# Statistics of an RMS norm: squares added in pairs on GpSimd, four ones-matrix products per block in place of eight, one product group later

## The edit

For 15 of the 28 norm blocks, (0, 1), (1, 1) and (1, 0) with four blocks each and "final" with its first three, the squares are written in 32 bits into a ring of three buffers, and GpSimd adds those of two chunks into one bf16 buffer. TensorE then makes four statistics products for the block. Within the third part they stand behind the group `fo == 2`, before behind `fo == 1`, and the root and the pieces of scaling and modulation shift with them. GpSimd's order of work changes: it waits for squares and adds them between its loads, and the clearing of the key and query buffers and some loads of the token mixing come behind the sums of the last block.

```diff
             def stats(tag, tb):
                 b = bank(ALLB, "rms", tag, tb)
+                if in_pairs(tag, tb):
+                    for p in range(4):
+                        on.wait_ge(*point("sqp", tag, tb, p))
+                        names = [("sq_read", tag, tb, p)] + ([("filled", "rms", tag, tb)] if p == 3 else [])
+                        e.matmul(PS(b), lhsT=onesm[:], rhs=sq_buf(p), start=(p == 0), stop=(p == 3)).then_inc(*done("pe_done", *names))
+                    return
                 for c in range(8):
...
-                            if part == 2 and tb and fo == 1:
+                            if part == 2 and tb and fo == 2:
                                 stats(tag, tb - 1)
...
-                        act(sq_buf(c), H(c, tb), AF.Square, ("sq", tag, tb, c))
+                        act(sq_part(tb, c) if in_pairs(tag, tb) else sq_buf(c), H(c, tb), AF.Square, ("sq", tag, tb, c))
...
             def behind(tag, tb, fo):
 
                 squares(tag, tb, (fo,))
-                if tb and fo == 1:
+                if tb and fo == (2 if in_pairs(tag, tb - 1) else 1):
                     root(tag, tb - 1)
-                if tb and tag != "final" and PIECES[fo]:
-                    modulate(tag, tb - 1, PIECES[fo])
+                if tb and tag != "final" and pieces(tag, tb - 1, fo):
+                    modulate(tag, tb - 1, pieces(tag, tb - 1, fo))
...
-                        tt(sq_buf(c), H(c, tb), H(c, tb), ALU.mult, ("sq", tag, tb, c))
+                        tt(sq_part(tb, c) if in_pairs(tag, tb) else sq_buf(c), H(c, tb), H(c, tb), ALU.mult, ("sq", tag, tb, c))
...
-            def project(l):
-                mix(("kc", l), l, 0)
-                mix(("k", l), l, 0)
+                if i == 0:
+                    mix(("kc", l), l, 0)
+                    mix(("k", l), l, 0)
+                elif l == 0:
+                    for c in range(FIRST):
+                        load(("win", 1, 0, c), ffn_w_in_d[1, 0, c])
+                for tb in range(4):
+                    pair_sums((l, 1) if i == 0 else (1, 0) if l == 0 else "final", tb)
+                    if i == 0 and tb == 2:
+                        first_mix_loads(l)
+
+            def pair_sums(tag, tb):
+                if not in_pairs(tag, tb):
+                    return
+                for p in range(4):
+                    on.wait_ge(*point("sq", tag, tb, 2 * p))
+                    on.wait_ge(*point("sq", tag, tb, 2 * p + 1))
+                    if tb:
+                        on.wait_ge(*point("sq_read", tag, tb - 1, p))
+                    e.tensor_tensor(out=sq_buf(p), in0=sq_part(tb, 2 * p), in1=sq_part(tb, 2 * p + 1), op=ALU.add).then_inc(
+                        *done("pool_done", ("sqp", tag, tb, p)))
+
+            def first_mix_loads(l):
                 on.wait_ge(*point("stored_h", l, 1))
                 on.wait_ge(*point("n", (l, 1), 1, 7))
                 e.dma_start(out=vw, in_=mixv_d[l]).then_inc(*landed("v_in_sw", ("vw", l)))
                 for g in range(2):
                     mix(("q", l, g), l, g)
                 e.dma_start(out=w1v[0:64, :, :, :], in_=w1_d[l]).then_inc(*landed("w1_in", ("w1", l)))
+
+            def project(l):
                 on.wait_ge(*point("n", (l, 1), 0, 7))
                 on.wait_ge(*point("stored_h", l, 0))
+                on.wait_ge(*point("sqp", (l, 1), 3, 3))
                 e.memset(hb(0, 16 * KB, F32)[64:128], 0.0).then_inc(*done("pool_done", ("qin", l)))
...
         PIECES = ((), (), (0, 1), (2,), (3,), (4,), (5,), (6, 7))
+        PAIR_PIECES = ((), (), (), (0, 1), (2,), (3,), (4, 5), (6, 7))
...
+        def in_pairs(tag, tb):
+
+            return tag in ((0, 1), (1, 1), (1, 0)) or (tag == "final" and tb < 3)
+
+        def pieces(tag, tb, fo):
+            return (PAIR_PIECES if in_pairs(tag, tb) else PIECES)[fo]
+
+        def sq_part(tb, c):
+            return av((84, 86, 98)[(tb * 8 + c) % 3] * KB, 2 * KB, F32)
...
         def sq_free(tag, tb, c):
 
-            return point("sq_read", tag, tb - 1, c) if tb else (None, 0)
+            if in_pairs(tag, tb):
+                n = tb * 8 + c - 3
+                return point("sqp", tag, n // 8, n % 8 // 2) if n >= 0 else (None, 0)
+            return point("sq_read", tag, tb - 1, 3 if in_pairs(tag, tb - 1) else c) if tb else (None, 0)
```

More of the change, by code:

```diff
@@ L952, in behind @@
                 squares(tag, tb, (fo,))
-                if tb and PIECES[fo]:
-                    scaled(tag, tb - 1, PIECES[fo])
+                if tb and pieces(tag, tb - 1, fo):
+                    scaled(tag, tb - 1, pieces(tag, tb - 1, fo))
             def ffn(l, i, sub, tag):
@@ L1282, in ffn @@
                 for part, (c0, c1) in enumerate(PARTS):
-                    for c in range(c0, c1):
+                    for c in range(FIRST if (l, i, part) == (1, 0, 0) else c0, c1):
                         if part == 0 and c == FIRST or part and c == c0 + 6:
@@ L1393, in gpsimd_program @@
                 ffn(l, 0)
-                while state["g_mod"]:
-                    mod_next()
+                assert not state["g_mod"]
                 if l == 0:
```

## What the kernel has to compute

```python
def _rmsnorm(x, g):
    x32 = x.astype(jnp.float32)
    y = x32 * lax.rsqrt(jnp.mean(x32 * x32, axis=-1, keepdims=True) + EPS)
    return y.astype(x.dtype) * g

def reference(...):
    h = x
    for l in range(DEPTH):                       # 2 layers
        ...
        n = _modulate(_rmsnorm(h, norm_g[l, 0]), mod[:, 0, 0], mod[:, 0, 1])
        h = h + 0.5 * mod[:, 0, 2] * _swiglu(n, ffn_w_in[l, 0], ffn_w_out[l, 0])
        n = _modulate(_rmsnorm(h, norm_g[l, 1]), mod[:, 1, 0], mod[:, 1, 1])
        ...                                       # sparse attention and gMLP in parallel, gated, merged
        h = h + mod[:, 1, 2] * (merged @ w_out[l])
        n = _modulate(_rmsnorm(h, norm_g[l, 2]), mod[:, 2, 0], mod[:, 2, 1])
        h = h + 0.5 * mod[:, 2, 2] * _swiglu(n, ffn_w_in[l, 1], ffn_w_out[l, 1])
    return _rmsnorm(h, final_g)
```

## Baseline

| what | value |
|---|---|
| time, median of 3 runs | 3190.16 us (3170.0 to 3401.91) |
| profiled execution, its own time | 3177.77 us |
| its span (slowest core) | 3176.1 us |
| spans of the eight cores | 3164.6 to 3176.1 us |
| TensorE busy | 3011.1 us, 95% |
| VectorE busy | 1478.8 us, 47% |
| ScalarE busy | 1146.0 us, 36% |
| GpSimd busy | 235.8 us, 7% |
| granted TensorE clock, mean | 0.986 on this core, 0.986 to 0.991 over the eight |

### Its profile

How to read it: one execution, slowest core, us unless ns; L and a number is a source line. 1 busy time by engine, 2 the same in 40 slices (tenths; PEclk the granted TensorE clock), 3 DMA queues, 4 the chain that set the end, 5 groups by cost and what they waited for, 6 DMA issues and landing times.

```text
span 3176.1 us, 48535 instructions; the slowest of 8 cores (3164.6 to 3176.1 us)
## 1 busy us (share of the span) xinstructions
PE 3011.1 (95%) x17259; PEld 1448.6 (46%) x17572; DVE 1478.8 (47%) x3060; ACT 1146.0 (36%) x1688; POOL 235.8 (7%) x370
## 2 busy tenths in 40 slices
PE   3899999898989999999999999999998999999998
PEld 1344444544555444444444444454454544444443
DVE  2463435474575443444354332356637645231316
ACT  3401015237777541111250101352577764201013
POOL 1000001021000000000000000011210000000000
PEclk9899999899999999999999999999999999999999
DMA  9356255622212443443323523171321144322202
GB/s 208 57 79 107 47 93 130 137 50 41 54 22 54 106 80 60 80 73 67 67 34 67 98 36 53 67 168 47 61 35 48 41 107 74 59 47 34 40 8 106
DMA packets 55977, 225.78 MB, mean 71 GB/s; under 512 B 9728, under 2 KB 16256, under 8 KB 50304
## 3 DMA queue, kind: packets, MB, share of 16 engines
q0 software_dynamic: 37472, 152.80, 29.1%
q1 hardware_dynamic: 18272, 69.87, 6.8%
HBM read 341.86 MB, written 25.17 MB: 116 GB/s over the span
## 4 chain that ended last, share of the span: by engine, by line
PE 88%; DVE 3%; issue 3%; DMA 3%; ACT 2%; DVEq 0%; POOL 0%; ACTq 0%; POOLq 0%; SPq 0%
PE ps L271 78%; PE ps L514 5%; PE ps L531 2%; PE ps L296 1%; ACT arena L653 1%; DMA arena<-ada_w 1%; DMA hs<-hT 1%; PE ps L517 1%; DVE hT L884 1%; DVE arena L884 1%; ACT nT L653 0%; DVE arena L894 0%; DMA arena<-mixw 0%; PE ps L486 0%; PE ps L455 0%
## 5 line engine op out<-in xcount | busy, mean ns | idle before, releaser
L271 PE MATMUL ps<-nT,arena 128*128 128x512 bf16 x7257 | 1643.9, 383 | 44.3 <-ACT nT L653 24.7
L653 ACT ACTIVATE arena<-ps 128x512 f32<-128x512 f32 (+5 forms) x1096 | 775.9, 740 | 1644.7 <-PE ps L271 1498.5
L271 PEld LDWEIGHTS ps<-nT,arena 128*128 128x128 bf16 x7424 | 727.9, 99 | 922.2 <-issue 94.3
L271 PE MATMUL ps<-arena 128*128 128x512 bf16 (+1 forms) x3747 | 803.1, 369 | 5.4 <-DVE hT L884 0.6
L884 DVE TENSOR_TENSOR arena<-arena,ps 128x512 bf16<-128x512 f32 x352 | 242.0, 687 | 848.7 <-PE ps L271 784.6
L271 PEld LDWEIGHTS ps<-arena 128*128 128x128 bf16 (+1 forms) x3840 | 365.6, 98 | 418.6 <-issue 5.2
L894 DVE SCALAR_TENSOR_TENSOR hT<-ps,der,hT 128x512 f32<-128x512 f32 x448 | 333.4, 749 | 318.0 <-PE ps L271 311.2
L531 PEld LDWEIGHTS ps<-hT,arena 128*128 128x128 bf16 x3296 | 160.9, 97 | 112.0 <-issue 6.8
L514 PE MATMUL ps<-arena,hT 128*128 128x512 bf16 x560 | 175.4, 378 | 7.8 <-ACT arena L653 4.7
L531 PE MATMUL ps<-hT,arena 128*128 128x65 bf16 x3296 | 175.1, 194 | 3.0 <-DVE hT L884 1.7
L653 ACT ACTIVATE nT<-arena,modT,der 128x512 bf16<-128x512 f32 x192 | 145.7, 804 | 33.8 <-DVE arena L884 33.1
(11 more groups left out here) (101 smaller groups left out, 1253.2 us busy)
## 6 DMA issues: line engine op xcount, KB each, us to landing
arena<-ffn_w_in POOLq DMA_DIRECT2D x88, 512.0 KB, 6.1
arena<-mixw POOLq DMA_DIRECT2D x80, 512.0 KB, 6.2
arena<-ada_w POOLq DMA_DIRECT2D x72, 512.0 KB, 6.2
arena<-ffn_w_out POOLq DMA_DIRECT2D x8, 2048.0 KB, 19.4
hs<-hT SPq DMA_DIRECT2D x8, 2048.0 KB, 9.7
hT<-hs SPq DMA_DIRECT2D x8, 2048.0 KB, 11.4
hT<-x SPq DMA_DIRECT2D x4, 2048.0 KB, 22.5
arena<-c_rope SPq DMA_DIRECT2D x16, 512.0 KB, 6.6
```

The source lines that it names most:

```text
L271: ins = e.matmul(out, lhsT=lhsT, rhs=rhs, start=(i == 0), stop=(i == len(pairs) - 1))
L653: e.activation(out=out, in_=in_, func=func, **kw).then_inc(*done("act_done", *names))
```

## On the chip

New time over old: 0.9969, so close to no change.

The changed kernel takes 3162.42 us (median of 21 runs), the kernel before 3174.77 us (median of 21 runs). The ratio is 0.9969, 95% interval 0.9960 to 0.9978: faster by 0.31%, some 9.8 us, which is 0.0031 times 3175 us. In some executions of either kernel the cores of a die ran at a lower clock and the time came out longer; the medians are over all executions, every ratio and interval over the others alone. Of the profiled execution the slowest core's span is 3160.6 us, with eight cores from 3152.6 to 3160.6 us. The mean granted clock of the cores behind the ratio is 0.990 for both kernels, alike to 0.0001, and a core with 0.001 less was some 2 to 3 us longer, so the gain isn't one of clock.

A forecast was written before the change was run, and what follows sets the result against it. TensorE was taken to bound the kernel where the change acts: 12.9 us of products, 11.2 us after two blocks drop out, less small delays, about 10.5 us saved. Forecast 3171 us, range 3154 to 3192 us.

The forecast's parts named there:

- The main cause: End of a feed-forward, TensorE without gaps: four fewer statistics products give back 0.86 us a block, 12.9 us over 15 blocks.
- About 10.5 us less: Whole kernel: the forecast sum of savings and costs, a third of a per cent.
- The absolute forecast: Whole kernel: 3171 us, range 3154 to 3192 us, set from earlier runs at 3170.0 and 3190.16 and a profiled 3177.77 us.
- a late last block falls into the wait for the store: Last block of each (l, 1) norm: two of three delays of 0 to 0.7 us fall into TensorE's 3.81 us wait.
- took 1.7 us off for two layers: Last block of each (l, 1) norm: savings behind the store's start only lengthen the wait; two blocks drop out, 11.2 us left.
- the three costs: Last blocks: GpSimd's addition and handoffs have a thin 1.7 us margin, so lateness costs 0 to 0.7 us, three times.
- the second piece in the last but one group: Last two groups of a last block: two pieces in each may make VectorE and ScalarE deliver some 0.5 us later.
- The addition on GpSimd: GpSimd, idle here: adding 512 columns estimated at 0.5 to 1.3 us, against 3.44 us, two groups, for each pair.
- 0.3 us was said: Final norm: its end may slip 0.3 us.
- the strongest way to a slower kernel: GpSimd's additions and clearing slow VectorE or delay mixing loads; each layer waits some 15 us more, ending near 3205 us.

## Review

### Why the prediction was right, and which of its terms were not

**The main cause held: the gain is the statistics products that TensorE no longer makes.** The prediction priced a product at 0.215 us and four at 0.86 us, in a stretch where TensorE is never idle. After the change neighbouring blocks lie 14.68 us apart and before 15.54 us, 0.86 us less, in every norm concerned. The proof is a variant of the changed kernel that issues the four products twice and leaves all else: its ratio to the kernel before was 1.0001 (0.9991 to 1.0011), that of the change 0.9969 (0.9960 to 0.9978). The later place of the statistics gives nothing by itself: with it alone the ratio was 1.0016 (0.9991 to 1.0040).

**The size held too.** "About 10.5 us less" was forecast, and 0.0031 of 3175 us, 9.8 us, was measured. The absolute forecast, 3171 us, lies 8.6 us above the measured 3162.42 us. Most of that is its starting point: it set out from three runs and a profile between 3170.0 and 3190.16 us, and 21 runs of the same kernel have their median at 3174.77 us.

**The step that failed: that a late last block falls into the wait for the store.** The prediction said that what is saved behind the start of the last store only lengthens TensorE's wait, and took 1.7 us off for two layers. That part holds. It then said that VectorE and ScalarE may be some 0.5 us late in the last block and that two of the three costs "fall into the wait for the store". But the store starts when VectorE has written the last hT chunk, so such a delay moves the store itself, and the wait's end with it. In layer 0 the store started 2.35 us ahead of the last statistics before, and 1.21 us after: 1.14 us late. In layer 1 it is the same 1.2 us on every core after, against 2.36 us before where TensorE ran at its upper level. TensorE's wait in layer 0 grew from 3.8 to 5.8 us, not all of it by the change. From the last block's first statistics product to the end of that wait it is 17.48 us before and 19.36 us after; of these 1.88 us, 1.14 us are the later start and 0.74 us a longer store, 19.83 us against 19.09. The 0.86 us saved ahead of the wait lengthens it too, and gives nothing.

**What makes that chunk late: VectorE's scaling stands still behind GpSimd's addition.** Two scalings took 2.22 us instead of 1.28 us where an addition had started 0.2 us ahead. With the same later pieces and no additions (eight products, squares in 16 bits) they took 1.28 us, and the store came 0.13 us late instead of 1.14 us. With the additions kept and the two scalings moved behind the last chunk, the store's lead was 2.36 us again, and with a store of the same length, 19.8 us, TensorE was released 1.15 us sooner, counted from the last statistics. So of the 1.14 us about 1.0 us is the standstill and 0.13 us the second piece in the last but one group, which was all that the prediction had seen.

**The other terms.** The addition on GpSimd was estimated at 0.5 to 1.3 us and takes 1.27 us by its median, 1.32 us by its mean: the upper end, which still fits into the 3.44 us of the two product groups that make a pair. GpSimd made the last product of a last block wait 0.39 us; 0 to 0.7 us was said. In the final norm the last block's eight statistics products took 2.53 us from first start to last end where they took 2.27 us, 0.26 us more, and 0.3 us was said. What the prediction named as the strongest way to a slower kernel, some 15 us more in each layer through late loads or a slower VectorE, didn't come: VectorE's busy time rose from 1478.8 to 1499.3 us over the whole span, but TensorE's wait for VectorE ahead of the gMLP's first products, between 540 and 632 us, is 4.7 us in both kernels, its other wait for VectorE there rose by 0.2 us only, and the kernel is faster.

**Sum by the traces.** Each of the two norms ahead of the token mixing saves 2.58 us in three blocks and loses 1.14 us at the store, which leaves 1.44 us; the norm between the layers saves 3.44 us less 0.14 us; the final norm saves 2.58 us less 0.26 us. That is 2.9 + 3.3 + 2.3, some 8.5 us, within the interval's 7.0 to 12.7 us. On the median core 8.2 us were measured (3165.4 to 3157.2 us). So of 12.9 us of products about a third is lost, nearly all of it ahead of the token mixing: 1.7 us in the two last blocks, as the prediction had it, and 2.3 us by the late starts of the store. With the pairs taken out of the two norms there, the ratio was 0.9976, so those eight of the 15 blocks add only some 2 us.

**What stays open.** The store itself took mostly 16 to 20 us from core to core and execution to execution, once 13 us, with the same bytes, and TensorE's wait behind it follows. Why it differs was not tried. It is one reason why the worth of the eight blocks isn't known to a microsecond; the granted clock, which differed by 0.001 between the two kernels compared for it, is another. The kernel with the later place alone lies some 5 us (0.0016) above the kernel before in its point estimate. How that comes about was not resolved either; its interval holds 1.

### What to carry to other kernels

Where an engine is never idle, work taken from it is worth its start-to-start time, and the price is paid by what the replacement delays. Look for the transfer or wait that ends the stage and ask which instruction starts it: a delay ahead of that instruction costs in full, while a saving behind it gives nothing, as it only lengthens the wait. Put no GpSimd work that reads SBUF against VectorE instructions with two SBUF inputs in the last steps before such a start; move the VectorE work that nobody waits for behind the one that starts the transfer.

### What the runs showed of the hardware

An addition of two 128x512 f32 tiles into bf16 takes GpSimd 1.27 us, VectorE's scaling of the same shape 0.68 us. By the Trainium skill, "GPSIMD Engine Reference", section 3.1, an addition costs GpSimd about 2.6 cycles an element; 512 elements at its 1.2 GHz would be an estimated 1.1 us. The trace has 0.16 us more.

Which VectorE instruction waits depends on where its inputs lie. On the slowest core of the changed kernel the 39 scalings with both inputs in SBUF (`arena<-hT,arena`) that overlapped an addition took 0.96 us in the mean, and the other 153 took 0.68 us. The updates with one tile input in PSUM (`hT<-ps,der,hT`) took 0.75 us in both cases, 62 with an addition under way and 386 without. The groups of one line show the spread (duration min/median/max in ns), first the changed kernel, then the one before:

```profile
L890 DVE TENSOR_TENSOR arena<-hT,arena x192: 673/684/1625, 46.4 to 2702.6; 128x512 f32<-128x512 f32 x192
L890 DVE TENSOR_TENSOR arena<-hT x92: 681/687/2193, 20.3 to 3138.5; 128x512 bf16<-128x512 f32 x77, 128x512 f32<-128x512 f32 x15
```

```profile
L884 DVE TENSOR_TENSOR arena<-hT,arena x192: 675/683/694, 47.8 to 2714.1; 128x512 f32<-128x512 f32 x192
L884 DVE TENSOR_TENSOR arena<-hT x92: 681/686/693, 20.7 to 3154.9; 128x512 bf16<-128x512 f32 x92
```

The medians are the same, and only the longest grow, from 0.69 to 1.6 and 2.2 us: some instructions stand still and the rest are untouched, which is no general slowing. The Trainium skill, "SBUF — State Buffer", section "Who interferes with whom", says that a VectorE instruction with two SBUF inputs contends with a GpSimd instruction that reads SBUF, and one with at most one SBUF input outside the two-port modes does not. The trace agrees on both.

The granted clock can fall behind a wait. In the kernel before, TensorE came out of its 3.81 us wait mostly at the lower level, 1.2 GHz, on the slowest core (granted clock 0.53 from 566.62 to 573.00 us), while on core 2, behind 3.53 us, it kept the upper one, 2.4 GHz (granted clock 1.00 from 567.17 to 570.80 us); the same 16 products took 6.55 and 3.61 us. The row of core 2:

```profile
567.17 3.61 PE L271 MATMUL ps<-nT,arena 128*128 128x512 bf16 x16 [3.53 <-ACT hT L653]
```

So here a wait behind the store cost about 3 us more than its own length, and two cores of one kernel with nearly the same wait differed by it.
